# mLSTM denominators as row products, convolution shifts by transfer, the last expert by halves

## The diff under test

- The shift matrices and their products go. ScalarE issues two transfers per 512-column block of `u` that copy it on chip, one row earlier and one row later, for both token groups; VectorE multiplies the three rows' taps and adds them (five operations for each block and group instead of four).
- The denominators are summed as rows: four products of 32 columns over all 512 columns of the scores, and four over the state's normaliser; ScalarE copies the rows, and five small products with a constant turn them into columns. The new normalisers come from two 32-column products, and leave as rows in two stores.
- The order in the mixer changes: the first transform comes ahead of the last mixer products, one transform is in flight ahead of the heads' rows.
- The loads of the normaliser state and the router move from the start to the mixer, and the filter's output weights are loaded behind the first norm. One weight tile moves ahead in the stream, and 18 idle products stand around the first norm.
- The last down product of each expert is done in two halves, each taken over when it is ready. For the last expert GpSimd adds the sum of the seven others to the residual and multiplies gate by gate row beforehand; VectorE then has two operations per half and group, and each half and group is stored when it is ready.

```diff
--- before.py
+++ after.py
...
         put_in(columns(w_in, base_g, 16)[0])
+        put_in(columns(w_in, base_q, TW)[0])
         put_ada(4)
-        for i in range(4):
+        put_ada(5)
+        for i in range(1, 4):
             put_in(columns(w_in, base_q + TW * i, TW)[0])
             put_ada(5 + i)
...
+            gp.memset(nst[:], 0.0).then_inc(pz, 1)
+            gp.memset(onz[:], 0.0).then_inc(pz, 1)
+            pool.wait_ge(pz, 5)
+            gp.memset(onz[:, 31:32], 1.0).then_inc(pz, 1)
...
-            gp.dma_start(hyhw3, a["hy_w3"][0]).then_inc(ld_h, 16)
-            pool.wait_ge(pz, 3)
+            pool.wait_ge(x_l, 4)
+            gp.dma_start(hyhw3, a["hy_w3"][0]).then_inc(ld_h3, 16)
...
-                gp.dma_start(nst[:, 4 * d:4 * d + 4], a["state_n"][0, 0, d].rearrange("h n -> n h")
-                             ).then_inc(ld_n, 16)
-            gp.dma_start(msm[:, 0:64].rearrange("p (k n) -> p k n", k=KD),
-                         a["moe_w_router"][0].rearrange("(k p) n -> p k n", p=P)).then_inc(ld_r, 16)
-            gp.dma_start(msm[:, 64:72], a["moe_b_router"].to_broadcast([P, NE])).then_inc(ld_r, 16)
-
-            pool.wait_ge(x_l, 4)
...
+            pool.wait_ge(f_nrm, 2)
+            gp.memset(earlier[0:1], 0.0).then_inc(sh_z, 1)
+            gp.memset(later[96:P], 0.0).then_inc(sh_z, 1)
...
+                        gp.dma_start(nst[:, 30 + d:127 + d:32], a["state_n"][0, 0, d].rearrange("h n -> n h")
+                                     ).then_inc(ld_n, 16)
+                    gp.dma_start(msm[:, 0:64].rearrange("p (k n) -> p k n", k=KD),
+                                 a["moe_w_router"][0].rearrange("(k p) n -> p k n", p=P)).then_inc(ld_r, 16)
+                    gp.dma_start(msm[:, 64:72], a["moe_b_router"].to_broadcast([P, NE])).then_inc(ld_r, 16)
...
+            pool.wait_ge(gb_l, 128)
+            pool.wait_ge(r_ok, 1)
+            pool.wait_ge(cb_t, 4 * (NE - 1))
+            last_gate = rw[:, 68:88].rearrange("p (g e) -> p g e", g=G)[:, :, NE:NE + 1]
+            for q in range(4):
+                g, c = q // 2, slice(512 * (q % 2), 512 * (q % 2) + 512)
+                chained(gp.tensor_tensor(stage[:], acc[:, g, c], Gb[:, g, c], ALU.mult))
+                chained(gp.tensor_tensor(x[:, g, c], x[:, g, c], stage[:], ALU.add))
+                chained(gp.tensor_scalar(acc[:, g, c], Gb[:, g, c], last_gate[:, g, :], None, ALU.mult))
+                pool.sem_inc(x_sum, 1)
...
+                eng.wait_ge(y_half, expert_of(f, t) + 1)
+                sc.copy(y_hi[:, 0:512], bank[4][:, :]).then_inc(y_a, 1)
                 eng.wait_ge(used, n_split(f, at_w(f, t)))
-                sc.copy(y_hi[:, 0:512], bank[4][:, :])
                 sc.copy(y_hi[:, 512:D], bank[5][:, :]).then_inc(y_a, 1)
...
+            def shift_rows(w):
+
+                if w == 0:
+                    eng.wait_ge(sh_z, 2)
+                else:
+                    eng.wait_ge(cv_ok, 2 * w)
+                eng.wait_ge(tj_t, 7 + 2 * w + 2)
+                uw = u[:, :, HW * w:HW * w + HW]
+                eng.dma_start(earlier[1:P], uw[0:P - 1]).then_inc(sh_l, 16)
+                eng.dma_start(later[0:P - 1], uw[1:P]).then_inc(sh_l, 16)
...
             take_pair(7, block_of(u, 0))
+            shift_rows(0)
             high(IN[10])
             take_spectra(4)
             take_spectra(5)
             high(IN[11])
-            take_pair(9, block_of(u, HW))
-            high(IN[12])
             weights(0)
             weights(1)
+            take_pair(9, block_of(u, HW))
+            shift_rows(1)
+            high(IN[12])
+            weights(2)
+            weights(3)
             high(IN[13])
             take_pair(11, block_of(u, 2 * HW))
+            shift_rows(2)
             high(IN[14])
-            weights(2)
-            weights(3)
+            eng.wait_ge(wt_mm, 4)
+            eng.wait_ge(den_r, 1)
+            sc.copy(den_rows[:, 0:512], bank[5][:, :]).then_inc(den_s, 1)
+            eng.wait_ge(den_r, 2)
+            sc.copy(den_rows[:, 512:512 + P], bank[3][:, 320:320 + P]).then_inc(den_s, 1)
             take_pair(13, lambda g, b: sc.activation(sigo[:, g, :], b[:, :], ACT.Sigmoid))
             stage_rows(1)
             for d in range(NDIR):
                 eng.wait_ge(cs_ok, d + 1)
                 sc.copy(cout[:, d, :], bank[4 + d][:, :]).then_inc(cs_t, 1)
-            sc.copy(sml[:, 240:248], bank[3][:, 288:296]).then_inc(cs_t, 1)
             eng.wait_ge(hs_q, 1)
             sc.activation(sml[:, 40:48], sml[:, 32:40], ACT.Sqrt, bias=C("eps"), scale=1.0 / HD).then_inc(hs_r, 1)
+            eng.wait_ge(cs_ok, 3)
+            eng.wait_ge(cv_ok, 6)
+            sc.copy(new_n, bank[0][0:64, :]).then_inc(cs_t, 1)
+            eng.wait_ge(cs_t, 3)
+            for d in range(NDIR):
+                eng.dma_start(o["n"][0, 0, d].rearrange("(a h) n -> a (h n)", a=1), new_n[32 * d:32 * d + 1, :]
...
+            def store(r):
+
+                for i in range(2):
+                    c = slice(512 * i, 512 * i + 512)
+                    for g, name in enumerate(("y_prompt", "y_sample")):
+                        eng.wait_ge(fin, 4 * r + 2 * i + g + 1)
+                        eng.dma_start(o[name][0][:, c], x[:, g, c]).then_inc(stored, 16)
...
-            def conv_taps(c):
+            def short_conv(c):
 
                 w, g = c // 2, c % 2
-                uc = u[:, g, HW * w:HW * w + HW]
+                uc, before, after = u[:, g, HW * w:HW * w + HW], earlier[:, g, :], later[:, g, :]
                 eng.wait_ge(ld_cw, 16 * (w + 1))
-                eng.wait_ge(tj_t, 7 + c + 1)
-                if c >= 2:
-                    eng.wait_ge(cv_mm, c - 1)
-                for i in range(2):
-                    ins = v_.tensor_tensor(hyT0[:, 2 * (c % 2) + i, :], uc, convw[:, 2 * i, :], ALU.mult)
-                ins.then_inc(cw_ok, 1)
-                eng.wait_ge(cw_ok, c + 1)
+                eng.wait_ge(sh_l, 32 * (w + 1))
+                v_.tensor_tensor(before, before, convw[:, 0, :], ALU.mult)
                 link(v_.tensor_tensor(uc, uc, convw[:, 1, :], ALU.mult))
-
-            def conv_sum(c):
-                w, g = c // 2, c % 2
-                uc = u[:, g, HW * w:HW * w + HW]
-                eng.wait_ge(cv_mm, c + 1)
-                v_.tensor_tensor(uc, uc, bank[4 + c % 2][:, :], ALU.add).then_inc(cv_ok, 1)
+                v_.tensor_tensor(after, after, convw[:, 2, :], ALU.mult)
+                link(v_.tensor_tensor(uc, uc, before, ALU.add))
+                v_.tensor_tensor(uc, uc, after, ALU.add).then_inc(cv_ok, 1)
...
             low(IN[9])
-            conv_taps(0)
-            conv_taps(1)
             low(IN[10])
-            conv_sum(0)
-            conv_sum(1)
+            short_conv(0)
+            short_conv(1)
             low(IN[11])
-            conv_taps(2)
-            conv_taps(3)
-            low(IN[12])
             weighted(0)
             weighted(1)
-            conv_sum(2)
-            conv_sum(3)
-            low(IN[13])
-            conv_taps(4)
-            conv_taps(5)
-            low(IN[14])
+            low(IN[12])
+            short_conv(2)
+            short_conv(3)
             weighted(2)
             weighted(3)
-            conv_sum(4)
-            conv_sum(5)
+            low(IN[13])
...
             fft_product(0)
+            low(IN[14])
+            short_conv(4)
+            hyena_gate(0)
+            short_conv(5)
...
-            hyena_gate(0)
+            fft_product(1)
+            hyena_gate(1)
             head_rows(0)
             head_rows(1)
-            fft_product(1)
+            fft_product(2)
...
-                for h in range(G):
-                    combined(NE * r + NE - 1, r, NE - 1, h)
+                if r == 0:
+                    eng.wait_ge(x_sum, 4)
+                else:
+                    eng.wait_ge(stored, 16 * 4)
+                for i in range(2):
+                    c = slice(512 * i, 512 * i + 512)
+                    for g in range(G):
+                        eng.wait_ge(cb, 4 * (NE * r + NE - 1) + 2 * i + g + 1)
+                        out = last_bank(i, g)[:, :]
+                        if r == 0:
+                            link(v_.tensor_tensor(acc[:, g, c], out, acc[:, g, c], ALU.mult))
+                        else:
+                            link(v_.scalar_tensor_tensor(acc[:, g, c], out, gates[:, g, NE:NE + 1], acc[:, g, c],
+                                                         ALU.mult, ALU.add))
+                            link(v_.tensor_tensor(acc[:, g, c], acc[:, g, c], Gb[:, g, c], ALU.mult))
+                        eng.sem_inc(cb_t, 1)
+                        v_.tensor_tensor(x[:, g, c], x[:, g, c], acc[:, g, c], ALU.add).then_inc(fin, 1)
 
             experts(0)
             crowded = eng.value_load(flag[0:1, 0:1], min_val=0, max_val=1)
             with eng.If(crowded > 0):
                 experts(1)
-            eng.wait_ge(gb_l, 128)
```

(217 more changed lines are left out.)

13 lines of the change are left out of this document (4 added, 9 removed).

## The program it belongs to

```python
def short_conv3(x, w):
    L = x.shape[1]
    xp = jnp.pad(x, ((0, 0), (1, 1), (0, 0)))
    return xp[:, :L] * w[0] + xp[:, 1:L + 1] * w[1] + xp[:, 2:] * w[2]
...
        s = jnp.einsum("bhtd,bhsd->bhts", qc, kc) * w_intra
        num = jnp.einsum("bhts,bhse->bhte", s, vc) + w_inter[..., None] * jnp.einsum("bhtd,bhde->bhte", qc, C)
        den = jnp.sum(s, axis=-1) + w_inter * jnp.einsum("bhtd,bhd->bht", qc, n)
        h = num / jnp.maximum(jnp.abs(den), jnp.exp(-m_t))[..., None]
...
        n_new = decay[..., None] * n + jnp.einsum("bhs,bhsd->bhd", w_tok, kc)
...
    for e in range(N_EXPERTS):
        out = out + gates[:, e:e + 1] * swiglu(xt, w1[e], w3[e], w2[e]).astype(jnp.float32)
```

## Baseline

| | before |
|---|---|
| median of 3 runs | 1426.8 us (1423.72 to 1427.9) |
| the profiled execution: time, span | 1426.66 us, 1424.8 us |
| busy share PE / DVE / ACT / POOL | 95% / 73% / 57% / 2% |
| PE's share of the chain that ended last | 87% |
| GB/s moved, first nine slices of 35.6 us | 328 310 330 336 328 199 295 191 214 |

### Its profile

The page is one execution under the profiler, slowest core; times in us unless marked ns, Lnnn a source line. Parts: engine busy times, 40 slices in busy tenths (PEclk is TensorE's granted clock), DMA queues, the critical chain, the costliest instruction groups (busy, mean ns, idle before and its releaser), DMA issues.

```text
span 1424.8 us, 16335 instructions
## 1 busy us (share of the span) xinstructions
PE 1352.3 (95%) x6382; PEld 1052.3 (74%) x6382; DVE 1040.3 (73%) x1008; ACT 811.0 (57%) x893; POOL 29.6 (2%) x52
## 2 busy tenths in 40 slices
PE   5889998999999988999999999999999999999994
PEld 1566564778888777788888888888888888888883
DVE  0446447754544685578898898998988988989885
ACT  1343212444334556467777777777777777777672
POOL 3000000000000200000000000000000000000000
PEclk9799999999999999999999999999999999999997
DMA  9899958765555522459999999999999999999990
GB/s 328 310 330 336 328 199 295 191 214 195 183 177 187 175 74 90 148 187 363 365 355 351 340 347 363 366 348 337 349 339 366 366 345 342 347 363 364 345 336 32
DMA packets 289348, 405.17 MB, mean 284 GB/s; under 512 B 16117, under 2 KB 224272, under 8 KB 289200
## 3 DMA queue, kind: packets, MB, share of 16 engines
q1 hardware_dynamic: 282048, 391.23, 80.4%
q0 software_dynamic: 2944, 8.47, 1.9%
q10 hardware_dynamic: 4272, 4.34, 0.9%
HBM read 402.12 MB, written 1.87 MB: 284 GB/s over the span
## 4 chain that ended last, share of the span: by engine, by line
PE 87%; DVE 5%; ACT 3%; DMA 3%; issue 1%; SPq 1%; DVEq 0%
PE bank L1773 84%; DMA raw<-in_w_ada 2%; PE bank L2140 2%; DVE w_lo L506 1%; DMA raw<-in_ev_w_in 1%; ACT arena L1044 1%; SPq L607 1%; ACT w_hi L499 1%; DVE Gb L1211 0%; PE bank L1829 0%; ACT xn L795 0%; DVE x_lo L1219 0%; PE bank L2237 0%; PE bank L2271 0%; DVE arena L1763 0%
## 5 line engine op out<-in xcount | busy, mean ns | idle before, releaser
L506 DVE TENSOR_TENSOR w_lo<-raw,w_hi 128x2048 fp32r<-128x2048 f32 (+1 forms) x238 | 543.3, 2284 | 157.2 <-ACT w_hi L499 155.5
L499 ACT CAST w_hi<-raw 128x2048 fp32r<-128x2048 f32 (+1 forms) x238 | 451.8, 1899 | 138.4 <-PE bank L1773 85.1
L1773 PE MATMUL bank<-w_hi,x_hi 128*128 128x512 f32 x1072 | 433.8, 405 | 6.3 <-DVE x_lo L1219 1.7
L1773 PE MATMUL bank<-w_lo,x_hi 128*128 128x512 f32 x1072 | 422.6, 394 | 0.0
L1773 PE MATMUL bank<-w_hi,x_lo 128*128 128x512 f32 x1072 | 419.9, 392 | 0.0
L1773 PEld LDWEIGHTS bank<-w_hi,x_hi 128*128 128x128 f32 x1072 | 202.0, 188 | 55.3 <-issue 9.5
L1773 PEld LDWEIGHTS bank<-w_hi,x_lo 128*128 128x128 f32 x1072 | 202.3, 189 | 46.5
L1773 PEld LDWEIGHTS bank<-w_lo,x_hi 128*128 128x128 f32 x1072 | 202.5, 189 | 38.6 <-issue 0.2
L506 DVE TENSOR_TENSOR w_lo<-arena,w_hi 128x2048 fp32r<-128x2048 f32 x88 | 201.7, 2292 | 36.3 <-ACT w_hi L499 36.3
L499 ACT CAST w_hi<-arena 128x2048 fp32r<-128x2048 f32 x88 | 168.0, 1910 | 28.0 <-PE bank L1773 28.0
L1773 PE MATMUL bank<-w_hi,g_hi 128*128 128x512 f32 x440 | 174.1, 396 | 1.8 <-DVE g_lo L1487 1.8
(11 more groups left out here) (281 smaller groups left out, 923.3 us busy)
## 6 DMA issues: line engine op xcount, KB each, us to landing
raw<-in_moe_w SPq DMA_DIRECT2D x352, 512.0 KB, 5.5
arena<-in_moe_w SPq DMA_DIRECT2D x176, 512.0 KB, 5.4
raw<-in_w_ada SPq DMA_DIRECT2D x96, 512.0 KB, 6.9
raw<-in_ff_w SPq DMA_DIRECT2D x66, 512.0 KB, 4.4
raw<-in_ev_w_in SPq DMA_DIRECT2D x28, 512.0 KB, 8.5
raw<-in_at_w_qkv SPq DMA_DIRECT2D x12, 512.0 KB, 4.4
raw<-in_ev_w_out SPq DMA_DIRECT2D x8, 512.0 KB, 6.3
Gb<-gate_rows POOLq DMA_DIRECT2D x8, 512.0 KB, 4.5
```

Source lines behind the costliest of these rows:

```text
L499: nc.scalar.copy(w_hi[:, t % SPL, c], place[:, c]).then_inc(hi_ok, 1)
L506: nc.vector.tensor_tensor(w_lo[:, t % SPL, c], raw_slot(n)[0][:, c], w_hi[:, t % SPL, c].bitcast(F32), ALU.subtract).then_inc(lo_ok, 1)
L1773: return pe.matmul(out, lhsT, rhs, start=start, stop=stop)
```

## On the chip

Change in run time: +8.5%.

| | before | after |
|---|---|---|
| median | 1427.35 us (1423.72 to 1428.36, 4 runs) | 1549.4 us (1546.55 to 1550.28, 4 runs) |
| profiled span | 1424.8 us | 1548.2 us |

The kernel is slower: ratio 1.085, 95% interval 1.083 to 1.087, +122 us. The forecast was 1403 us.

The account below looks back on a forecast made before the run. The prediction took TensorE, with nearly full transfer queues close behind, to bound the mixer, and a serial chain the end. It summed 1426.8 - 12 (mixer) - 2 (start) - 10 (end) = 1403 us, range 1392 to 1415.

Parts of the forecast that it names:

- the price of the shifted rows: In the mixer, 3.1 MB of shifted rows at 330 GB/s would take 9.4 us of queues with little room before 185 us.
- The strongest way to end slower: Queues bound the mixer: TensorE's 16 us save nothing, shifts add 9.4, GpSimd slows the last expert 6; 1432 us; slower 0.05.
- The mixer's gain: In the mixer, 16 us less TensorE work set against 3.1 MB of shifted rows was given 12 us.
- 16 us of saved TensorE work: In the mixer, shift products (10.8 us) and 1-column products (7.45) go, their replacement costs 2.4: net 16 us.
- The new denominators: In the mixer, about 1.0 us for rows, 0.4 for the state's, 1 for turning them back: 2.4 us in all.
- The start: At the kernel's start, the reordering, idle products included, gets 2 us, as its weights come at the queues' speed.
- The end: After the last product: issue gap 2.9, four operations 2.8, half-by-half stores 3, split overlap 2 us saved; called 10.

## Review

### Why the prediction was wrong

**The step that failed: the price of the shifted rows.** The forecast priced the 3.1 MB of shifted rows at 330 GB/s, the rate of the weight stream, 9.4 us of queue time, let them run beside the other work, and put their issue at nothing. They moved at 25 GB/s when alone, because each copy has 127 rows. Measured in the kernel after the change: from 302 to 328 us, while the last copies land, the transfers show 25 GB/s and ScalarE's queue 5.9% of 16 engines, one engine's worth; a pair of copies took 58 to 65 us from its first issue to VectorE's first use of it; and ScalarE stood 22 to 25 us in the issue of the second copy of each pair, so that no weights were rounded. VectorE stood 31 to 37 us at the convolution for each pair, and TensorE waited up to 34 us for operations that stand behind the convolution in VectorE's list. Its granted clock was 0.59 of full speed from 155 to 195 us, and 0.50, its lower level of 1.2 GHz, where it stood still (302 to 328 us).

**The main cause, shown.** With the same copies cut into 112 and 15 rows, and nothing else changed, the kernel took 1410.3 us instead of 1549.4: 139 us hang on the row count. With 128 rows copied to the same rows it took 1406.5 us, with 126 and 1 rows 1408.2, with 113 and 14 rows 1520.4. So neither the place on chip, nor ScalarE's queue, nor the odd offset, nor full queues made it slow: one row moved the time by over 100 us either way. The counts that were fast (112, 126, 128) have a divisor of 14 or 16, the slow ones (113, 127) none up to 16 but 1. The Trainium skill, in DMA: Bandwidth & Descriptors, section Why a DMA increments its semaphore by 16 and not by 1, says that a copy runs on the largest number of engines up to 16 that divides the size of its slowest dimension, here the rows, and gives 127 partitions as an example of a copy on one engine. The times of the five counts tried here agree, and so do the small packets on ScalarE's queue, 2 for a pair of 127-row copies and 62 for the same pair cut into 112 and 15 rows. By that rule the shape in the diff would have given the warning.

**The queue of another engine is no way out.** With the 127-row copies issued by GpSimd the kernel took 1493.8 us: ScalarE no longer stopped, but a pair still took 41 to 46 us, and the kernel stayed 84 us above the one with 112 and 15 rows. The same section says that on GpSimd's queue some copies of 127 rows spread over all 16 engines; these did not: while the third pair landed they moved 36 GB/s, 1.5 engines' worth.

**The strongest way to end slower was the wrong one.** It put the loss on full queues, 1432 us. In the stretches in which VectorE stood for the copies the queues were at 0.12 to 0.37 of their share. The range's upper end, 1415 us, and 0.91 for faster came from pricing a new kind of transfer by its bytes, with no row of such a transfer to go by.

**The mixer's gain, 12 us in the forecast.** This was 16 us of saved TensorE work less 4 us for the copies. The saved work was real: with the copies left out the mixer, from TensorE's start on an adaLN tile at about 110 us to the first product of the output projection, took 119.4 us (110.16 to 229.56) instead of 137.6 (114.23 to 251.87), 18 us less, and the kernel 1396.4 us. That it is more than 16 would fit TensorE's granted clock: from 185 to 215 us, where the one-column products lay, it was 0.89 before the change and is 1.00 here.

With spread copies the mixer gained, in one trace each, 1.9 us (112 and 15 rows), 8.2 us (128 rows to the same rows) and 9.2 us (126 and 1 rows). The kernels took 1410.3, 1406.5 and 1408.2 us, so copies that are spread cost 10 to 14 us of the whole, and not the 4 us that the forecast left for them; the kernel before took 1425.0 us beside some of these runs and 1428.5 beside the others, so this is coarse. Three things are in it: room in the queues, which from 110 to 150 us were as full without copies as with them (1.01 and 1.02 of their share), VectorE's waits for the landings (10.4 us in the three blocks with 112 and 15 rows), and the clock that TensorE had after its own waits (0.84 from 150 to 185 us with 112 and 15 rows, 1.00 without copies). How much each is stays open.

That the range of 1392 to 1415 us holds these kernels is in part luck: with 112 and 15 rows the start gave 3 us more than priced and the mixer 10 us less.

**The small terms.** The new denominators were priced at 2.4 us. At full clock they took 1.07 + 0.40 + 1.18 = 2.65 us (126 and 1 rows, and without copies), near the estimate; with 112 and 15 rows 3.7 us, behind a wait of 4.0 us for VectorE and at a granted clock of 0.52 from 185 to 188 us. Before the change the one-column products took 3.90 + 3.55 us, with a clock of 0.71 from 194 to 202 us. The start, with its idle products, was given 2 us and gave 4.7; TensorE's granted clock from 36 to 110 us rose from 0.88 to 0.95, and no run takes the parts of the new start one by one. The end was given 10 us and gave 9.8 from the last down product on. Left out of that price is 1.9 us in the last expert, where VectorE's subtraction of 2.28 us took 2.89 while GpSimd worked; the way to end slower had put it at 6 us. The Trainium skill, in GPSIMD Engine Reference, section Specifications, says that GpSimd shares its interfaces to the on-chip memory SBUF with VectorE and that VectorE's instructions with two inputs there contend. The subtraction has two such inputs, and the trace agrees.

In the trace with 112 and 15 rows the start gave 5.2 us, the mixer 1.9 and all behind it 9.8. So with the row count mended the change is worth about 15 us (0.9898 of before, 0.9873 to 0.9923), the way that was forecast. As it stands it costs 122.

### What to carry to other kernels

Before pricing a transfer by its bytes, look at its outer size: a shift by one row turns 128 rows into 127, and a copy that would run over all engines runs on one. Cut it (126 and 1, 112 and 15) so that each large piece has a divisor of 14 to 16. And a transfer that replaces products is only free where the queues and the engine that waits for it have room: here 16 us of TensorE's work came back as 2 to 9.

### What the runs showed of the hardware

- A copy of 127 or 113 rows, 2 KB per row and token group, issued by ScalarE moved on one DMA engine, 24 to 27 GB/s when alone; a pair of copies took 53 to 65 us. With pieces of 112, 126 or 128 rows a pair took 10 to 14.5 us.
- Two copies of 127 rows issued by GpSimd moved 36 GB/s together, 1.5 engines' worth, beside the tail of the weights (258 to 270 us), and took 41.5 to 45.7 us.
- The issue of the next copy on ScalarE's queue stopped the engine for 22 to 25 us behind a 127-row copy and 18 to 23 us behind a 113-row copy; behind one of 112, 126 or 128 rows it took 0.6 to 1.1 us.
- GpSimd's multiplications and additions of 128x512 fp32 in the last expert took 1.3 to 5.6 us each by the profile, whose spans on GpSimd are rough; VectorE's take 0.69. Beside them VectorE's subtractions of 128x2048 went from 2.28 to 2.89 us (2.61 for those from `arena`), while its operations with one input in a TensorE bank kept their 0.41 us.
